# Router logits from residual rows transposed by halves, with the norm's scale vector folded into the router weights

**Profile.** The page is one execution under the profiler, slowest core; times in us unless marked ns, Lnnn a source line. Parts: engine busy times, 40 slices in busy tenths (PEclk is TensorE's granted clock), DMA queues, the critical chain, the costliest instruction groups (busy, mean ns, idle before and its releaser), DMA issues.

```text
span 1261.2 us, 22104 instructions
## 1 busy us (share of the span) xinstructions
PE 1109.5 (88%) x9299; PEld 768.5 (61%) x9299; DVE 495.4 (39%) x980; ACT 228.0 (18%) x414; POOL 110.8 (9%) x97
## 2 busy tenths in 40 slices
PE   7999989898989999899999988999777777777776
PEld 4888858777678888767873555555344344344432
DVE  5644433775647567434343553111111111111117
ACT  5000010435430121021111112212111111111100
POOL 0500000000000000000001221111111111111100
PEclk9999979999999999998999999999999999999998
DMA  9532122212220112152729268999999999999985
GB/s 349 216 144 100 67 90 68 62 64 75 59 68 22 52 53 47 42 168 97 256 98 417 72 253 321 421 419 421 426 421 423 426 424 421 428 423 422 425 333 203
DMA packets 54249, 293.15 MB, mean 232 GB/s; under 512 B 10123, under 2 KB 12237, under 8 KB 42634
## 3 DMA queue, kind: packets, MB, share of 16 engines
q1 hardware_dynamic: 48994, 283.56, 57.6%
q0 software_dynamic: 5184, 8.54, 1.8%
HBM read 277.12 MB, written 24.23 MB: 239 GB/s over the span
## 4 chain that ended last, share of the span: by engine, by line
PE 55%; DMA 25%; issue 6%; SPq 5%; DVE 3%; ACT 2%; POOLq 1%; POOL 1%; DVEq 0%; ACTq 0%
PE psum L755 53%; DMA arena<-in_e_down 17%; SPq L709 3%; DMA arena<-in_e_up 3%; PE psum L760 2%; DMA arena<-scratch_x 2%; DVE arena L1648 2%; ACT arena L1395 2%; DMA arena<-scratch_x,arena 1%; DVE arena L1651 1%; POOLq L2432 1%; POOL arena L2433 1%; DMA scratch_x<-arena 1%; SPq L731 1%; DMA arena<-in_w_mem_kv 0%
## 5 line engine op out<-in xcount | busy, mean ns | idle before, releaser
L755 PE MATMUL psum<-arena 64*64 64x64 f32 (+11 forms) x8792 | 1045.9, 335 | 128.4 <-DMA arena<-in_e_gate 30.6
L755 PEld LDWEIGHTS psum<-arena 64*64 64x64 f32 (+4 forms) x8792 | 714.9, 150 | 435.3 <-issue 206.0
L1648 DVE TENSOR_TENSOR arena<-arena,psum 128x256 f32<-128x256 f32 (+5 forms) x204 | 101.8, 502 | 391.3 <-PE psum L755 261.6
L1395 ACT ACTIVATE arena<-psum 128x512 f32<-128x512 f32 (+10 forms) x130 | 76.8, 615 | 571.7 <-PE psum L755 362.7
L1648 DVE TENSOR_TENSOR arena<-arena 128x512 f32<-128x512 f32 (+16 forms) x197 | 145.9, 755 | 31.6 <-PE psum L755 10.2
L760 PE MATMUL psum<-arena 128*128 128x128 f32 (+4 forms) x507 | 73.4, 278 | 13.3 <-DVE arena L1648 3.3
L760 PEld LDWEIGHTS psum<-arena 128*128 128x128 f32 (+4 forms) x507 | 54.2, 145 | 46.5 <-issue 32.3
L1648 DVE TENSOR_TENSOR arena<-psum,arena 128x256 f32<-128x256 f32 (+4 forms) x88 | 47.7, 551 | 74.3 <-PE psum L755 73.9
L2304 DVE COPY arena<-arena 128x1 uint32 (+1 forms) x32 | 4.9, 154 | 149.6 <-PE psum L755 149.6
L2441 POOL DMA_INDIRECT arena<-scratch_x,arena x32 | 32.8, 1025 | 252.1 <-DVE arena L2295 243.0
L1622 ACT ACTIVATE arena<-psum 128x256 f32<-128x256 f32 x32 | 12.3, 384 | 221.8 <-PE psum L755 221.8
(11 more groups left out here) (120 smaller groups left out, 220.4 us busy)
## 6 DMA issues: line engine op xcount, KB each, us to landing
arena<-in_e_up SPq DMA_DIRECT2D x32, 2048.0 KB, 37.0
arena<-in_e_gate SPq DMA_DIRECT2D x30, 2048.0 KB, 36.5
arena<-in_e_down SPq DMA_DIRECT2D x19, 2048.0 KB, 36.9
arena<-in_e_down SPq DMA_DIRECT2D x45, 512.0 KB, 34.5
arena<-in_w_in SPq DMA_DIRECT2D x24, 512.0 KB, 4.2
arena<-in_w_in SPq DMA_DIRECT2D x11, 1024.0 KB, 4.9
scratch_gates<-arena SPq DMA_DIRECT2D x24, 260.0 KB, 4.4
arena<-scratch_gates SPq DMA_DIRECT2D x8, 780.0 KB, 4.8
```

The source lines that it names most:

```text
L755: return pe.matmul(out, a, b, start=start, stop=stop)
L1395: return act.activation(out, a, ACT.Copy)
L1648: return v.tensor_tensor(out, a, b, op)
```

**Starting point.**

| what | value |
|---|---|
| time, median of 3 runs | 1273.99 us (1264.63 to 1277.6) |
| the profiled execution's own time | 1263.02 us |
| its span in the trace | 1261.2 us |
| TensorE matmul, busy | 1109.5 us (88%) |
| TensorE weight load, busy | 768.5 us (61%) |
| vector engine, busy | 495.4 us (39%) |
| scalar engine, busy | 228.0 us (18%) |
| GpSimd, busy | 110.8 us (9%) |
| mean granted clock of TensorE | 0.982 of full speed |
| read from and written to DRAM | 277.12 MB and 24.23 MB |

**Task.**

```python
def layer_norm(x, g, b):
    mu = jnp.mean(x, axis=-1, keepdims=True)
    var = jnp.mean(jnp.square(x - mu), axis=-1, keepdims=True)
    return (x - mu) * lax.rsqrt(var + LN_EPS) * g + b
...
xp = layer_norm(ALPHA * xp + merged @ p['w_o'], ln1_g, ln1_b)
xp = layer_norm(ALPHA * xp + hier_moe(xp, *moe_w), ln2_g, ln2_b)
...
def hier_moe(xt, w_group, b_group, w_router, b_router, e_gate, e_up, e_down):
    gl = xt @ w_group + b_group
    g_idx = jnp.argmax(gl, axis=-1)
    g_w = jax.nn.softmax(gl, axis=-1)[rows, g_idx]
    el = (xt @ w_router + b_router).reshape(n, N_GROUPS, EXPERTS_PER_GROUP)[rows, g_idx]
    top_v, top_i = lax.top_k(el, TOP_K)
    gates = g_w[:, None] * jax.nn.softmax(top_v, axis=-1)
    experts = g_idx[:, None] * EXPERTS_PER_GROUP + top_i
    return routed_experts(xt, experts, gates, e_gate, e_up, e_down)   # silu(x@gate) * (x@up) @ down, per row
```

**Change tried.** The router now takes its logits from the residual rows before they are normalized. With r the reciprocal deviation, m the mean, g and b the norm's vectors and W the router weights, the logits are r·(x @ (g·W)) − r·m·sum(g·W) + (sum(b·W) + bias). The vector engine folds g into the weights ahead of the stage, TensorE forms the two sums with a matmul of ones, and the transposed copies are plain. Since no statistics are needed, each half of 512 columns is transposed and multiplied on its own, right after its residual is added. The scale and offset of the row-major tile move from GpSimd to the vector engine. Scratch of the routing moves to other places, so that the up weights of expert 2 have their buffer earlier; the table matrices are 64 slots wide and used twice; the last tile's write stands ahead of two weight loads in the SyncE queue; and the first expert's gate product stands ahead of the table for extra blocks.

```diff
@@ -353,6 +353,7 @@
         MG = view(ZSo, KD, N)
         wo = [view(MGo + 2 * MGW, KD, 512), view(KKo, KD, 512)]
         wr = view(MGo + 2 * MGW + 4096, KD, NG + NE)
+        wb = view(ZSo + 4160 + 512, KD, NG + NE)
         assert MGo + 2 * MGW + 4096 + KD * (NG + NE) <= 53200
 
 
...
@@ -363,34 +364,42 @@
 
         EW = KD * FF
         E2o = Zo + 5120 + EW + F2
-        R0 = [ZSo + 4160]
+        R0 = [0, 0]
+
+        def scratch_at(lo, hi):
+            R0[:] = lo, hi
 
         def R(*dims):
             v = view(R0[0], *dims)
             R0[0] += int(np.prod(dims))
-            assert R0[0] <= ZSo + SF * N
+            assert R0[0] <= R0[1]
             return v
 
         T5 = NT + 1
-        SK = R(2, T5, P)
-        LG = R(T5, NG + NE)
+        scratch_at(C0 + CAT["cos"][0], C0 + CAT["sel8"][0])
+        SK = R(2, T5, SB)
+        wsum = R(2, NG + NE)
+        lsum, lbias, ltile = R(NG + NE), R(NG + NE), R(NG + NE)
         g1, i1 = R(1), R(1)
...
@@ -618,12 +627,12 @@
             wov = I["w_o"].rearrange("(c p) n -> p c n", p=P)
             sp.wait_ge(s["out_done"], 16 * 17)
             sp.dma_start(wo[0], wov[:, :, 0:512]).then_inc(s["out_in"], 16)
-            sp.dma_start(wr, I["router_w"].rearrange("(p c) n -> p c n", c=KD)).then_inc(s["out_in"], 16)
+            sp.dma_start(wr, I["router_w"].rearrange("p h c n -> p (h c) n")).then_inc(s["out_in"], 16)
             for k in range(G_MERGE + 1, N_GATE):
                 gate_step(k, k % 2, ahead=False)
             sp.dma_start(gb[:, 0, :], I["ln1_g"].partition_broadcast(P)).then_inc(s["out_in"], 16)
             sp.dma_start(gb[:, 1, :], I["ln1_b"].partition_broadcast(P)).then_inc(s["out_in"], 16)
-            sp.dma_start(lnT, I["ln1_T"]).then_inc(s["out_in"], 16)
+            sp.dma_start(lnT, I["ln1_T"].rearrange("p a h c -> p a (h c)")).then_inc(s["out_in"], 16)
             for q in range(2):
                 merge_load(q + 2, q)
             sp.wait_ge(s["oa_ready"], 1)
...
@@ -657,26 +666,30 @@
                     sp.wait_ge(s["x1_spilled"], 16 * step)
                 sp.dma_start(X["x1"][t * P:t * P + rows(t), :], x1[0:rows(t), t, :]).then_inc(s["x1_spilled"], 16)
                 if step == 1:
-                    sp.dma_start(ed3[0], wd[3][:, 0, :]).then_inc(s["fourth_in"], 16)
-                if step >= 2:
-                    c = slice(2 * (t - 1), 2 * t)
-                    sp.dma_start(eg3[:, c, :], wg[3][:, c, :]).then_inc(s["fourth_in"], 16)
+                    sp.dma_start(ed3[0], wd[3][:, 0, :]).then_inc(s["fourth_ln2_in"], 16)
+                if 2 <= step < Q - 1:
+                    fourth_gate(t - 1)
+
+            def fourth_gate(t):
+                c = slice(2 * t, 2 * t + 2)
+                sp.dma_start(eg3[:, c, :], wg[3][:, c, :]).then_inc(s["fourth_ln2_in"], 16)
 
             for step in range(Q - 1):
                 spill_x1(step)
+            sp.wait_ge(s["x1_spilled"], 16 * (Q - 1))
+            fourth_gate(NT - 2)
             sp.wait_ge(s["h_made"], 2 * Q - 1)
             sp.dma_start(eu[1], wu[1]).then_inc(s["ew1u_in"], 16)
             sp.dma_start(ed[1][:, 1:4, :], wd[1][:, 1:4, :]).then_inc(s["ew1d_in"], 16)
+            spill_x1(Q - 1)
             sp.dma_start(eg[2][:, 3:8, :], wg[2][:, 3:8, :]).then_inc(s["ew2g_in"], 16)
-            sp.wait_ge(s["logits_made"], Q)
+            sp.dma_start(eu[2], wu[2]).then_inc(s["ew2u_in"], 16)
             sp.dma_start(ed2[3], wd[2][:, 3, :]).then_inc(s["ew2d_in"], 16)
-            spill_x1(Q - 1)
+            sp.wait_ge(s["x1_spilled"], 16 * Q)
             for k in range(1, 3):
-                sp.dma_start(ed3[k], wd[3][:, k, :]).then_inc(s["fourth_in"], 16)
-            sp.wait_ge(s["x1_spilled"], 16 * Q)
-            sp.dma_start(eg3[:, 6:8, :], wg[3][:, 6:8, :]).then_inc(s["fourth_in"], 16)
+                sp.dma_start(ed3[k], wd[3][:, k, :]).then_inc(s["fourth_ln2_in"], 16)
+            sp.dma_start(eg3[:, 6:8, :], wg[3][:, 6:8, :]).then_inc(s["fourth_ln2_in"], 16)
             sp.wait_ge(s["route_step"], 3)
-            sp.dma_start(eu[2], wu[2]).then_inc(s["ew2u_in"], 16)
             sp.dma_start(ed2[2], wd[2][:, 2, :]).then_inc(s["ew2d_in"], 16)
 
 
...
@@ -1183,22 +1196,25 @@
             pe.wait_ge(s["merged"], KD + 2)
 
             pe.wait_ge(s["out_in"], 96)
-            def logits(step):
+            def logits(step, halves):
                 u = tile_at(1, step)
-                pe.wait_ge(s["x1T_ready"], 2 * step + 2)
-                for c in range(KD):
-                    last = mm(bank(6, Q, NG + NE)[0:rows(u), u, :], x1T[:, (step + 1) % 2, c, 0:rows(u)], wr[:, c, :], c == 0, c == KD - 1)
-                last.then_inc(s["logits_made"], 1)
-
-            def turn_normed(step):
+                pe.wait_ge(s["x1T_ready"], 4 * step + 2 * halves[-1] + 2)
+                for h in halves:
+                    for c in range(h * KD // 2, (h + 1) * KD // 2):
+                        last = mm(bank(6, Q, NG + NE)[0:rows(u), u, :], x1T[:, (step + 1) % 2, c, 0:rows(u)], wr[:, c, :], c == 0, c == KD - 1)
+                if h == 1:
+                    last.then_inc(s["logits_made"], 1)
+
+            def turn_rows_of(step, halves):
                 u = tile_at(1, step)
                 n = rows(u)
-                pe.wait_ge(s["ln_scaled"], Q + step + 1)
+                pe.wait_ge(s["h_used"], 2 * step + halves[-1] + 1)
                 if step:
-                    pe.wait_ge(s["x1T_ready"], 2 * step)
-                for c in range(KD):
-                    last = turn(bank(4, KD, P)[:, c, 0:n], x1[0:n, u, c::KD])
-                last.then_inc(s["x1_turned"], 1)
+                    pe.wait_ge(s["x1T_ready"], 4 * step + 2 * halves[0] - 2)
+                for h in halves:
+                    for c in range(KD // 2):
+                        last = turn(bank(4 + c // 2, 2, 2, P)[:, h, c % 2, 0:n], x1[0:n, u, h * 512 + c:(h + 1) * 512:KD // 2])
+                last.then_inc(s["x1_turned"], len(halves))
 
             def rank_in_tile(step):
                 u = tile_at(1, step)
...
@@ -1212,12 +1228,17 @@
             def pads(out):
                 return mm(out, const("sel8t")[:, 0:P], const("padcol").unsqueeze(2).to_broadcast(list(out.shape)), True, False)
 
+            def both(out, slots, codes, last):
+                for g in range(2):
+                    made = mm(out[g * SB:g * SB + SB], slots, codes, False, last)
+                return made
+
             def into_table(step):
                 u = tile_at(1, step)
                 n = rows(u)
                 pe.wait_ge(s["picked"], step + 1)
                 for k in range(2):
-                    last = mm(bank(3, 2, NE), SK[:, k, u, :], VB[:, u, k, :, :], False, step == Q - 1 and k == 1)
+                    last = both(bank(3, 2, NE), SK[:, k, u, :], VB[:, u, k, :, :], step == Q - 1 and k == 1)
                 return last
 
             def keep_warm(n):
...
@@ -1225,33 +1246,40 @@
                     mm(bank(2, 512), const("ones"), const("sel8t"))
 
             pe.wait_ge(s["gate_out"], N_GATE)
+            pe.wait_ge(s["router_folded"], 1)
+            mm(bank(6, 2, NG + NE, off=Q * (NG + NE)), const("ones"), wsum).then_inc(s["router_folded"], 1)
             for c in range(KD):
                 for h in range(2):
                     last = mm(bank(0, 512)[h * 64:h * 64 + B, :], MG[:, c, T:N], wo[h][:, c, :], c == 0, c == KD - 1)
             last.then_inc(s["h_made"], 1)
-            for step in range(1, Q):
+
+            def h_products(step, h, after):
                 t = tile_at(1, step)
-                if step >= 2:
-                    pe.wait_ge(s["h_used"], step - 1)
-                for h in range(2):
-                    for c in range(KD):
-                        last = mm(bank(2 * (step % 2) + h, 512), MG[:, c, t * P:t * P + P], wo[h][:, c, :], c == 0, c == KD - 1)
-                        if h == 1 and c == 3:
-                            logits(step - 1)
-                    last.then_inc(s["h_made"], 1)
-                    if h == 0:
-                        turn_normed(step - 1)
-                rank_in_tile(step - 1)
-            pe.wait_ge(s["h_used"], Q - 1)
+                for c in range(KD):
+                    last = mm(bank(2 * (step % 2) + h, 512), MG[:, c, t * P:t * P + P], wo[h][:, c, :], c == 0, c == KD - 1)
+                    for at, task in after:
+                        if at == c:
+                            task()
+                last.then_inc(s["h_made"], 1)
+
+            h_products(1, 0, [])
+            turn_rows_of(0, (0, 1))
+            h_products(1, 1, [(1, lambda: logits(0, (0, 1))), (2, lambda: turn_rows_of(1, (0,))), (5, lambda: logits(1, (0,))),
+                              (6, lambda: rank_in_tile(0))])
+            for step in range(2, Q):
+                pe.wait_ge(s["h_used"], 2 * (step - 1))
+                h_products(step, 0, [(0, lambda: turn_rows_of(step - 1, (1,))), (2, lambda: logits(step - 1, (1,)))])
```

(155 more changed lines are left out.)

**Forecast.** From about 772 us the kernel was taken as DMA-bound, so the end moves with the weight stream's resume. Gains and losses summed to within 5 us of 771.66, leaning 3 us earlier: 1271 us, range 1261 to 1281.

**Effect.** Run time went up by 0.67%.

The changed kernel takes 1279.16 us (median of 14 runs, 1272.14 to 1284.6) against 1270.45 us for the kernel before (14 runs, 1261.36 to 1277.6); the ratio is 1.0067, with a 95% interval of 1.0044 to 1.009. It is slower, by some 8.5 us.

What follows compares the result with a forecast made beforehand.

Steps and rivals of the forecast that it cites:

- the landing of the last write: Last tile's write, ahead of two loads in SyncE's queue: meets a shorter queue, lands in 3 us rather than nearly 8.
- the first gather: First gather of rows after the last write: starts about when it did, beside a fuller queue; no price given.
- the stage up to the last residual: Bound by TensorE; fold, half of last tile's transposes and logits, and small stalls move last residual from 737.55 to near 741.5.
- the fold: Four vector operations on about 288 elements ahead of the stage: an estimated 1.8 us, by 0.49 us for 320 elements.
- first gate product: Expert 0's gate product, behind the first gather: no longer waits for the table for extra blocks; no size given.
- what the end hangs on: Behind the routing, queues are full at 424 GB/s; gains count only by bringing forward the weight stream's gapless start, before at 771.66.
- the hole: DMA share 0.15 from 760 to 764 us: expert 2's up weights load earlier and fill it, without moving the resume.
- its case for the slow side: Fold, stalls at half transposes and slower gather add up: stream resumes 12 us later, about 1287 us; slower by over 1%: 0.06.
- the chain from the last residual to the last write: Expert choice some 5 us shorter; two vector scalings of about 1.3 us each; last write issued 2 to 4 us after 747.94.

**Why the prediction had the wrong sign.**

The forecast was 1271 us, 3 us earlier than before, from a sum of gains and losses in the moment at which the weight stream resumes; measured were 1279.16 us, a ratio of 1.0067 (1.0044 to 1.009). The time lies in the range of 1261 to 1281 us, but the sign is wrong: the sum leaned to 3 us earlier, and the stream resumes 8.15 us later. Of these 11 us the landing of the last write makes up 3.3, the first gather 3.1, the TensorE work behind it 2.2 or more, and the stage up to the last residual 1.4.

**The main cause.** The expert weights resume later, and the end follows. Counted from the reload of the residual rows from DRAM, which opens the stage, expert 3's up weights, the first load that reuses a buffer, are issued at 119.85 us instead of 111.70. The two largest reasons are the fold of the norm's scale into the router weights, on which TensorE waits ahead of the whole output projection, and 4 MB of weight loads that now run beside the first gather of rows. With TensorE's wait for the fold put behind its first product the resume came 3.28 us earlier, with the 4 MB put behind the gather 3.25 us earlier; with both, the kernel takes 0.9987 (0.9959 to 1.0015) of the time before, and the slowdown is gone. A third reason is read from the traces and was not removed by any run: the first gate product ran partly at half the clock and took 5.26 us instead of 3.51.

**Right: what the end hangs on.** The prediction said that behind the routing the kernel is bound by DMA, so that only the moment counts from which weights stream without a gap. In eight traces whose resume moved over 18 us, the span behind it was 489.0 to 489.6 us.

**Half right: the hole.** Expert 2's up weights were to load earlier and so to fill the hole in the DMA work ahead of the resume, without moving the resume. They are issued earlier, at 759.15 us of the trace after, and the stream does wait until expert 0's up product frees a buffer at 785.56. But the hole was not filled, it came later: the DMA share was 0.00 from 779 to 782 us. With the 4 MB issued behind the gather it was filled, at a share of 0.89 to 1.03 from 773 us on, and the span behind the resume stayed at 489.3 us.

**Too small: the fold.** It was priced at 1.8 us, by an operation on 320 elements that takes 0.49 us. The two reductions took 0.64 us each, and TensorE started 2.46 us behind the reload instead of 0.02, 0.6 us more than the price. What was missed altogether is the clock: TensorE stood idle for 4.04 us instead of 1.61, and in the 4 us behind it the granted clock was 0.66 of full speed, that is, part of them at 1.2 GHz and not 2.4; with the wait moved it was 1.00, and the first products took 14.36 us instead of 16.17. The whole term is 4.26 us at the last residual, more than twice the price. The Trainium skill, page "TensorE: Matmul & The Clock Gate", section "What's actually happening", says that the throttled clock is the default and that activity releases it; the trace agrees, with 0.66 behind the longer wait and 1.00 without it. The other 2 us that the forecast allowed up to the last residual, for half of the last tile's transposes and logits and for small stalls, were near: with the wait moved, 1.04 us are left in one trace, and 2.7 in the two in which the clock also fell, to 0.60 and 0.66, behind a stall of 2.05 us. So the residual came 5.30 us later where 3.95 were forecast.

**Missing: the gather.** The prediction saw that the gather would run "beside a fuller queue" and gave it no price in its sum; a slower gather stood only in its case for the slow side, together with the fold and with stalls at the half transposes. The fold and the gather came; the stalls stayed near what the sum allowed. It took 7.93 us from GpSimd's instruction to the first transpose, instead of 4.79; with the 4 MB behind it, it took 3.83. This term alone is as large as the gain that was forecast, and of the other sign. The trace before had a price for it: of its five gathers up to 800 us the quickest landed after 4.0 us, and the slowest, in the full stream, after 8.8. The Trainium skill, page "DMA: Bandwidth & Descriptors", section "Queues, rings and completion order", says that each DMA engine takes turns between the queues that have work; the trace agrees so far as a gather takes 7.93 us beside SyncE's loads and 3.83 without most of them.

**Too large: the landing of the last write.** It was to land in 3 us instead of nearly 8, as it stands ahead of two loads in SyncE's queue. It took 6.08 us, and 7.05 to the gather, against 8.79 before: 1.74 us gained instead of 5. What failed is the step from a shorter queue to a nearly free one: 4.5 MB of loads were issued ahead of it from 747 us on, the write at 758.29, and the last of those loads landed only at 763.2. In all eight traces the write landed 1.2 to 1.3 us behind the last load ahead of it, whether it took 4.33 or 7.82 us, and a write of the same size with nothing ahead of it took 2.8. No run moved the loads ahead, so this cause is read from the traces and not tried.

**Near: the chain from the last residual to the last write.** The forecast let the router's choice come some 5 us sooner and the scaling on the vector engine cost 2.6. The chain took 9.69 us instead of 10.39. The forecast's terms do not add up to its words here: 3.95 us later, 5 sooner and 2.6 later make 1.5 us, not the 2 to 4 by which it put the write later; it went out 4.60 us later. With the scaling put back on GpSimd, where the kernel before has it, the resume came 10.09 us later, so the move to the vector engine was not the loss.

**Wrong: the first gate product.** It was credited with not having to wait for the table for extra blocks. But the buffer comes free with the up product, which stands behind both, and the piece from the gather's landing to that point grew from 10.14 to 12.29 us. The rows now land after 9.32 us in which TensorE is idle, and the granted clock is 0.50 of full speed from there to 778.5 us. At that clock the four transposes took 1.12 us instead of 0.66, and the gate product's pairs of matmuls started every 0.43 us instead of 0.21, which made it 1.75 us longer. With the gate product first, TensorE also waits 0.69 us for the copy of the transposed rows, which the table used to cover. The table itself, in half-width matrices used twice, took 1.53 us instead of 2.47. Putting the table back ahead of the gate product did not shorten the piece (12.59 us): the clock stayed at 0.50 to 779 us, through the table and part of the gate product. Six more dummy matmuls ahead of the gather brought the clock back to 1.00 for the transposes alone, and 0.68 us; it fell again in the gate product. No run kept it up through the product.

**What to carry to other kernels.**

When a long, DMA-bound part follows a serial stage, find the one event that starts it and split the time up to there into pieces, each with its own price; moving transfers ahead of that event helps only if the event doesn't itself hang on a small transfer that now runs beside them, or behind them. Work that is folded out of a loop has to stand where no engine waits for it: one wait ahead of the loop cost 2.44 us by its own length and 1.81 more in clock. A longer wait for a transfer can also slow what runs behind it, through the clock: here the gate product took 1.75 us more. And count from the last common event, since the stretch ahead of it differed here by 5.75 us in code that the change leaves almost as it was.

**What the runs showed of the hardware.**

Two kinds of vector instructions on 4 elements, one with two tensor inputs and one with a single input, lasted 2.03 and 2.05 us instead of 0.23 while GpSimd ran a tensor operation on 1024 elements, and ended within 0.02 us of it; a reduction on 4 elements beside them took its 0.16 us. The Trainium skill, page "SBUF — State Buffer", section "Who interferes with whom", says that the two engines share a port pair as an exclusive lock, that the order of issue decides which one is blocked, and that reductions don't take it on this chip; the trace agrees. The kernel with the scaling on GpSimd, in which this was seen, resumed its weights 10.09 us later; how much of that these holds make up was not tried alone.

A write of 512 KB that was issued behind loads in the same queue landed 1.2 to 1.3 us behind the last of them in eight traces of eight, 4.33 to 7.82 us after its issue; with no load ahead of it, it took 2.8 us.

The clock behind a short wait was not the same in every run: after the same 2.05 us in which TensorE waited for the vector engine, ahead of the first full tile's second half, the granted clock stayed at 1.00 in four traces and fell to 0.60 and 0.66 over 4 us in two others.
